# Storing the bfloat16 copies of the feed-forward weights one group earlier, and the gates' copies behind the first loads

## What was changed

Three things. `keep_at` names the group at whose load a block is stored: it was group 1 (`EARLY`) for q, k, v and for the blocks of the feed-forward (`up`, `dn`), and is now 1 for q, k, v alone and 0 for all others. `source_of` follows it: groups 1 to 3 load the feed-forward blocks from the copies, where group 1 loaded the float32 weights. Second, the stores of the blocks among the first five loads (those of the gates, `gb` and `ga`) are issued once all five loads and the cache loads behind them have been issued, where each was issued two loads after its own. Third, the table of turns is another one for every engine; the steps themselves are the same.

```diff
 TURNS = {
-    "PE": [(4, 8), (0, 23), (4, 3), (0, 2), (4, 2), (0, 2), (4, 3), (0, 1), (3, 8), (4, 2), (0, 2), (4, 3), (0, 2),
...
+    "PE": [(4, 8), (0, 23), (4, 3), (0, 2), (4, 2), (0, 2), (4, 3), (0, 1), (4, 2), (3, 8), (4, 3), (0, 3), (4, 2),
...
-    "SP": [(0, 52), (5, 13), (0, 11), (5, 11), (3, 16), (0, 83), (3, 7), (0, 193), (2, 3), (0, 34), (2, 11), (0, 57),
...
+    "SP": [(0, 52), (5, 24), (0, 11), (3, 16), (0, 83), (3, 7), (0, 193), (2, 3), (0, 34), (2, 11), (0, 57), (2, 2),
...
 def keep_at(w):
 
-    return EARLY if w in ("q", "k", "v") or w[:2] in ("dn", "up") else 0
+    return EARLY if w in ("q", "k", "v") else 0
...
                     if kept(g, w):
                         pending.append(entry)
-                    for held in [x for x in pending if BLOCKS.index(x) + 2 <= BLOCKS.index(entry)]:
+                    for held in [x for x in pending if max(NSLOT - 1, BLOCKS.index(x)) + 2 <= BLOCKS.index(entry)]:
                         keep(held)
...
             pool.wait_ge(*at("d_x", 0, 0))
             weights(BLOCKS[:NSLOT])
             caches_to_transpose()
+            for entry in list(pending):
+                keep(entry)
             weights(BLOCKS[NSLOT:NSLOT + 2])
             caches()
             weights(BLOCKS[NSLOT + 2:])
```

More of the change, by code:

```diff
@@ L372 @@
 TURNS = {
[35 rows of a table removed]
-    "ACT": [(4, 9), (0, 21), (4, 1), (0, 1), (4, 2), (0, 1), (4, 5), (0, 1), (3, 4), (4, 3), (0, 5), (4, 4), (0, 8),
[30 rows of a table removed]
-    "DVE": [(0, 7), (4, 11), (0, 18), (4, 2), (0, 2), (4, 4), (0, 1), (3, 8), (4, 3), (0, 1), (4, 2), (0, 2), (4, 2),
[29 rows of a table removed]
[35 rows of a table added]
+    "ACT": [(4, 9), (0, 21), (4, 1), (0, 1), (4, 2), (0, 1), (4, 5), (0, 1), (3, 4), (4, 7), (0, 12), (5, 3), (0, 1),
[29 rows of a table added]
+    "DVE": [(0, 7), (4, 11), (0, 18), (4, 2), (0, 2), (4, 4), (0, 1), (4, 1), (3, 6), (4, 1), (3, 1), (4, 1), (3, 1),
[30 rows of a table added]
 }
```

## The program it belongs to

```python
# x: (tokens, 1024); one layer; rms_norm in float32
q, k, v, ga, gb = split((rms_norm(x, g_mix_pre) @ w_in), 5 parts of 512)
u = ga * sigmoid(gb)
a = band attention (8 heads x 64, chunks of 64, 9 chunks of keys, bias by distance)
c = silu(group_layer_norm(depthwise causal conv of width 31 over u))
x = x + rms_norm(concat(rms_norm(a), rms_norm(c)) @ w_out, g_mix_post)
mk, mv = rms_norm(mem) @ w_mem_k, rms_norm(mem) @ w_mem_v
x = x + rms_norm(attention(rms_norm(x) @ w_mem_q, mk, mv) @ w_mem_o, g_mem_post)
x = x + rms_norm(square(relu(rms_norm(x) @ w_ffn_up)) @ w_ffn_down, g_ffn_post)
```

## Where the time went without the edit

| | before |
| --- | --- |
| time, median of 3 | 1141.51 us (1139.95 to 1257.53) |
| profiled execution, its own time | 1140.34 us |
| its span on the slowest core | 1139.2 us |
| spans of the eight cores | 1121.7 to 1139.2 us |
| TensorE busy | 1021.1 us (90%) |
| ScalarE busy | 676.1 us (59%) |
| VectorE busy | 585.1 us (51%) |
| mean granted TensorE clock, slowest core | 0.955 |
| moved by DMA | 203.16 MB |
| GpSimd's DMA queue, share of 16 engines | 56.3% |

### Profiler output for the unedited kernel

The page is one execution under the profiler, slowest core; times in us unless marked ns, Lnnn a source line. Parts: engine busy times, 40 slices in busy tenths (PEclk is TensorE's granted clock), DMA queues, the critical chain, the costliest instruction groups (busy, mean ns, idle before and its releaser), DMA issues.

```text
span 1139.2 us, 20857 instructions; the slowest of 8 cores (1121.7 to 1139.2 us)
## 1 busy us (share of the span) xinstructions
PE 1021.1 (90%) x6764; PEld 527.6 (46%) x6876; DVE 585.1 (51%) x926; ACT 676.1 (59%) x1515; POOL 91.8 (8%) x150
## 2 busy tenths in 40 slices
PE   3899777996779899999899789989899999999996
PEld 1455543443445555445446444444455444444442
DVE  4453777834746363353536666157446754372004
ACT  4664666753678756664457846546458963565334
POOL 1102000110000000001101001100000000000000
PEclk9998977998889999999999899999899999999999
DMA  9999996798794548379999968977773324358431
GB/s 208 228 198 123 181 193 125 140 184 173 158 183 114 109 106 196 99 194 240 238 234 201 265 168 219 207 240 253 260 251 127 112 89 190 111 174 307 148 112 74
DMA packets 64680, 203.16 MB, mean 178 GB/s; under 512 B 10370, under 2 KB 13232, under 8 KB 53408
## 3 DMA queue, kind: packets, MB, share of 16 engines
q0 software_dynamic: 44352, 145.94, 56.3%
q1 hardware_dynamic: 20224, 55.90, 15.8%
HBM read 206.87 MB, written 49.48 MB: 225 GB/s over the span
## 4 chain that ended last, share of the span: by engine, by line
PE 56%; DMA 13%; ACT 11%; issue 9%; DVE 8%; SPq 1%; ACTq 0%; DVEq 0%; POOL 0%; POOLq 0%
PE p_PB L899 14%; PE p_PB L1155 11%; PE p_PA L905 10%; PE p_PA L899 10%; DMA s_ring<-wts 4%; DMA s_xs<-y 3%; PE p_PA L1055 2%; DMA s_ring<-copies 2%; PE p_PA L1155 2%; DVE p_PA L1797 2%; ACT s_P L1323 2%; DMA mvo<-s_tCB 2%; PE p_PA L1018 2%; DMA copies<-s_ring 2%; ACT s_tCB L1461 1%
## 5 line engine op out<-in xcount | busy, mean ns | idle before, releaser
L899 PE MATMUL p_PB<-s_hnB,s_ring 128*128 128x512 bf16 x988 | 230.8, 385 | 6.7 <-DVE s_acc L1834 3.0
L1155 PE MATMUL p_PB<-s_ring,s_hid 128*128 128x512 bf16 x871 | 204.0, 382 | 5.5 <-ACT s_hid L1463 1.7
L899 PEld LDWEIGHTS p_PB<-s_hnB,s_ring 128*128 128x128 bf16 x1024 | 99.9, 99 | 121.0 <-issue 11.8
L1461 ACT ACTIVATE s_tCB<-p_PB 128x512 f32<-128x512 f32 (+1 forms) x160 | 82.2, 513 | 98.0 <-PE p_PB L899 94.8
L1155 PEld LDWEIGHTS p_PB<-s_ring,s_hid 128*128 128x128 bf16 x896 | 86.5, 99 | 101.4 <-issue 9.0
L899 PE MATMUL p_PA<-s_UV,s_ring 128*128 128x512 bf16 x532 | 124.2, 388 | 3.8 <-DVE s_UV L1548 1.5
L1834 DVE TENSOR_TENSOR s_acc<-s_acc,p_PB 128x512 f32<-128x512 f32 x84 | 56.8, 685 | 132.1 <-PE p_PB L1155 132.0
L905 PE MATMUL p_PA<-s_ring,s_mixT 128*128 128x512 bf16 x497 | 115.4, 386 | 7.5 <-DMA s_ring<-copies 3.4
L1463 ACT ACTIVATE s_hid<-s_tCB 128x512 bf16<-128x512 f32 x128 | 80.6, 630 | 12.6 <-ACT s_tCB L1461 1.1
L899 PEld LDWEIGHTS p_PA<-s_UV,s_ring 128*128 128x128 bf16 x544 | 53.3, 100 | 68.7 <-issue 10.7
L905 PEld LDWEIGHTS p_PA<-s_ring,s_mixT 128*128 128x128 bf16 x512 | 50.0, 99 | 67.8 <-issue 13.7
(11 more groups left out here) (245 smaller groups left out, 1417.7 us busy)
## 6 DMA issues: line engine op xcount, KB each, us to landing
s_ring<-copies POOLq DMA_DIRECT2D x60, 1024.0 KB, 6.8
s_ring<-wts POOLq DMA_DIRECT2D x50, 1024.0 KB, 19.5
copies<-s_ring POOLq DMA_DIRECT2D x27, 1024.0 KB, 19.7
s_xt<-xh SPq DMA_DIRECT2D x16, 512.0 KB, 9.5
y<-s_acc SPq DMA_DIRECT2D x14, 512.0 KB, 6.6
s_xs<-xh SPq DMA_DIRECT2D x12, 512.0 KB, 9.7
s_gbc<-gpost SPq DMA_DIRECT2D x12, 512.0 KB, 11.9
y<-s_xt SPq DMA_DIRECT2D x12, 512.0 KB, 3.8
```

Of the source, the lines that this page charges most:

```text
L899: m = mm(out[:, 0:n], lhsT=w[:, kc, oc * 128:(oc + 1) * 128], rhs=src[:, kc, c0:c0 + n], start=(kc == 0), stop=(kc == 7))
L1155: m = mm(out[0:r, :], lhsT=hidden(g)[:, (8 * c + kc) % 12, ti * 128:ti * 128 + r], rhs=w[:, kc, :], start=(kc == 0 and (c == 0 or not whol ...
L1461: activation(out=tCB[:, 0:n], in_=PB.of["up", g, c, j][:, 0:n], func=AF.Relu).then_inc(*up("relu", g, c, j))
```

## Forecast, written ahead of the run

The prediction took TensorE to bound the kernel in the stretches the change touches. It summed 1141.5 - 6 - 1 + 2 = 1136.5 us and predicted 1136 us, with a range of 1124 to 1150 us.

## On the chip

Change in run time: -1.3%.

| | before | after |
| --- | --- | --- |
| time, median | 1140.73 us (4 runs) | 1124.87 us (4 runs, 1121.13 to 1126.22) |
| ratio, 95% interval | | 0.9865 [0.9841, 0.9889] |
| profiled execution, its own time | 1140.34 us | 1121.13 us |
| span on the slowest core (core 0; core 7) | 1139.2 us | 1120.0 us |
| spans of the eight cores | 1121.7 to 1139.2 us | 1113.9 to 1120.0 us |

What follows compares the result with a forecast made beforehand.

Steps and rivals of the forecast that it cites:

- The bytes: Group 1's sixteen loads go from float32 weights to bfloat16 copies: about 16 MB of the kernel's 203 MB go.
- Turns placed anew change no amount of work, and I count nothing for them.: Whole kernel: the new table of turns leaves the amount of work unchanged, so it was counted as nothing.
- Of 19.2 us of idle I give back a third, 6 us, mainly the residual reads.: Group 1's feed-forward, 500 to 760 us: TensorE regains 6 us, mainly residual reads from y that a full DMA delayed.
- The sixteen stores keep slots longer in group 0's stage; I charge 2 us.: Group 0's stage: moved stores hold ring slots longer, TensorE's 5.08 us idle from 360 to 500 us can grow; costs 2 us.
- The fourth and fifth blocks arrive sooner, I count 1 us.: Kernel start: a later store, which held the weight queue 13.47 us at 21.31 us, lets these blocks arrive sooner; gains 1 us.
- The rival: Sixteen moved stores delay due loads, 1 to 2 us each; lower clock, some 1160 us; no chance of its own given.

## Looking back

### Why the prediction was right in its range and wrong in its size

The forecast was 1136 us in a range of 1124 to 1150 us and a gain of 5 us; the kernel took 1124.87 us, 16 us less than before, inside the range by 0.9 us. That it lies inside is luck, as the new turns, and what they and the transfers give only together, stood in the sum at nothing. That the transfers would relieve group 1's feed-forward was right, but the gain is three times the forecast. Step by step:

**The main cause.** Group 1's feed-forward blocks are read as rounded copies instead of float32, and the new turns let TensorE use that; neither gives the whole gain without the other. With everything changed but those loads the kernel took 1135.65 us (ratio to before 0.997), against 1124.87 us; the two keep the same pace up to the last output stores of group 0 (568.5 and 568.6 us) and part in group 1's feed-forward: the stores after group 2's memory attention come at 772.8 against 762.3 us. TensorE's 6.6 us of waits for ring blocks there (mean of eight cores) fall to none, and its granted clock from 570 to 760 us rises from 0.976 to 0.991. The same feed-forward transfers under the old turns made the kernel slower, 1142.73 us, ratio 1.0036 [1.0016, 1.0055], and with everything changed but the turns it took 1142.44 and 1142.94 us. The bytes came out as said, 16.8 MB less, but of the 206.87 MB read from HBM: the 203.16 MB moved count a block as it is written and did not change.

**"Turns placed anew change no amount of work, and I count nothing for them."** This is the step that failed most. The new turns alone gave 1134.23 us, ratio 0.9946 [0.9924, 0.9969], 5 to 6 us. No work changed, but TensorE's waits for ScalarE and VectorE between 570 and 765 us fell from 10.5 to 5.4 us, and its waits for ring blocks rose from 0.7 to 4.6 us. That nearly cancels, and where in the kernel the turns alone win their time stays open. Worse, by leaving the turns out I took the gains as a sum of parts. The turns decide whether an earlier transfer is worth anything: alone, the new turns and the feed-forward part (blocks stored at group 0's load, copies read from group 1 on) multiply to 0.9982, together they took 0.9903, which is 9 us that no sum of the two contains.

**"Of 19.2 us of idle I give back a third, 6 us, mainly the residual reads."** Right in the place, wrong in the cause, and the size hangs on the turns. From group 0's last output stores to the stores after group 2's memory attention, the feed-forward part saved 8.0 us with the new turns (201.7 to 193.7 us, mean of eight cores) and 1.7 us with the old ones (203.3 to 201.6 us), for under the old turns TensorE's waits between 570 and 765 us are 10.5 us for ScalarE and VectorE and only 0.7 us for the ring (mean of eight cores). A DMA share near 1.0 beside an idle TensorE is not yet a wait for DMA, and TensorE's waits in that stretch alone would have told. Residual reads are not the main part: VectorE's waits for them fell over the whole span from 37.5 to 33.2 us (mean of eight cores), but they fell as far, to 31.9 us, with everything changed except group 1's float32 loads, and that kernel took 1135.65 us. No run isolates what of them reached TensorE.

A copy also lands sooner than half of the bytes would say, though the two kinds of load ran beside different neighbours and no run separates that. The Trainium skill, "DMA: Bandwidth & Descriptors", section "Measured (HBM→SBUF, 128 partitions, SWDGE, issued from GpSimd)", has 6.15 us in the DMA engines for 1 MB, measured with the pair's other core idle. This case's copy loads are near it, a median of 6.8 us before and 7.4 us after from issue to landing, while a float32 block that lands as 1 MB took 19.5 and 22.4 us.

**"The sixteen stores keep slots longer in group 0's stage; I charge 2 us."** It depends on the turns too, and only part of the stores went where the step put them. On core 0 of the changed kernel seven of the sixteen were issued from 261 to 359 us, where the DMA share of the kernel before was already 0.78 (0.54 from 360 to 500 us), six from 370 to 476 us and three from 522 to 539 us. With the new turns the moved stores, with float32 loads kept in group 1, cost nothing up to group 0's end (568.5 against 569.5 us with the feed-forward part put back), and the medians differ by 1.8 us, 1135.65 against 1133.87 us, with intervals that overlap. With the old turns the feed-forward part costs 6.4 us by that point. Both turns show the DMA share between 280 and 490 us rising from about 0.63 to 0.83. Under the old turns TensorE's idle time rises from 17.8 to 19.8 us between 280 and 490 us, where its waits for ScalarE grow from 8.7 to 10.6 us, and from 3.1 to 5.2 us between 490 and 570 us, where 2.0 us of waits for ring blocks are new, and the granted clock falls from 0.962 to 0.954 and from 0.980 to 0.965. Why the old turns lose this and the new ones do not was not tested.

**"The fourth and fifth blocks arrive sooner, I count 1 us."** About right, as far as it can be told. With the gates' stores alone put back the kernel took 1127.78 us against 1124.87 us, with intervals that overlap (0.9903 [0.9881, 0.9925] and 0.9865 [0.9841, 0.9889]), and with the new turns but not the feed-forward part issuing them late made 1134.23 into 1133.87 us. The first store after group 0's memory attention comes 2.0 and 3.3 us earlier in these pairs (mean of eight cores). A size of 0 to 3 us stands, no more than that.

**The rival, stores that delay loads by 1 to 2 us each to some 1160 us,** did not come about; what it describes is seen in small with the old turns, where the kernel with the feed-forward part alone was slower by 3 to 4 us.

**The metric is the slowest core.** Over the timed executions the mean over the cores fell from 1130.7 to 1117.8 us, and what the slowest core lies above that mean fell from 7.5 to 5.4 us. So about 2 us of the gain is a smaller spread. With the feed-forward part alone the mean rose to 1133.9 us, with the new turns alone it fell to 1126.7 us.

### What to carry to other kernels

Before pricing a transfer that becomes cheaper, ask which wait of the bounding engine ends last in that stretch: here the DMA share was 0.95 and the bounding engine waited for ScalarE and VectorE. When an order of work is placed together with a change of the transfers, neither can be priced alone; run the two by two. And when a copy made on the way replaces a conversion on every load, make it at the first load if that stretch has room in its DMA share, and look at what the earlier store does to the slots there.

### What the runs showed of the hardware

The times of the two cores 0 and 1, 2 and 3, 4 and 5, and 6 and 7 go against each other. Over 30 executions of the kernel before, the spans within these pairs correlate at -0.52, -0.54, -0.49 and -0.55, and those of all other pairs of cores at 0.01 on average; the faster core of a pair took 1127.1 us on average and the slower 1134.9 us. Which one wins changes from run to run: in one execution with the feed-forward part alone the four pairs took 1126.5 and 1140.4, 1128.3 and 1138.8, 1126.0 and 1140.5, 1125.0 and 1136.3 us. All cores run the same program on data of the same size, which points to something that two of them share. The Trainium skill, "HBM Reference", section "Specifications (TRN2)", says that the two cores of a domain share its memory bandwidth, which fits these numbers. How far the two cores drift apart does not follow from the bytes alone: each core of the changed kernel reads 16.8 MB less, and the two differ less, 1115.6 and 1120.0 us over four executions, but with the same bytes under the old turns (the feed-forward part alone) they differ more, 1129.1 and 1138.8 us over ten. No run here separates memory from other things that a pair may share.

The granted clock depends on more than the sum of idle time. In the kernel before, the granted clock between 570 and 660 us was 0.934 of 2.4 GHz in the mean of all cores, with 11.0 us of idle TensorE, in the changed kernel 0.982 with 4.7 us. But with the feed-forward part alone under the old turns it was 0.940 with 8.3 us, and in the changed kernel with float32 loads in group 1 0.971 with 8.5 us: nearly the same idle time in the same stretch, at another clock. The Trainium skill, "TensorE: Matmul & The Clock Gate", section "HAM oscillation — how this bites in real kernels", describes how the clock falls behind waits on DMA; here the old turns' waits were for ScalarE and VectorE, and the clock was at its lowest there.
